# Local attention of the prompt: where the probabilities are multiplied by the inverse of their sum

**Trace summary.** How to read it: one execution, slowest core, us unless ns; L and a number is a source line. 1 busy time by engine, 2 the same in 40 slices (tenths; PEclk the granted TensorE clock), 3 DMA queues, 4 the chain that set the end, 5 groups by cost and what they waited for, 6 DMA issues and landing times. The chain is left out here.

```text
span 1882.4 us, 31485 instructions
## 1 busy us (share of the span) xinstructions
PE 1723.2 (92%) x13521; PEld 1623.6 (86%) x13521; DVE 828.4 (44%) x1251; ACT 620.8 (33%) x1071; POOL 589.5 (31%) x268
## 2 busy tenths in 40 slices
PE   6989888988999999999999997766998899999998
PEld 5988557986999999999998886555986899999998
DVE  4777285624521111135974443668654622121211
ACT  3343304533432222232422222245444433132312
POOL 1322102530444444443432221011531244444442
PEclk9999668998999999999999999778998999999999
DMA  4321122461433333322322111353353233333332
GB/s 119 92 80 40 40 26 68 124 202 59 127 99 91 90 91 93 97 82 80 96 72 68 45 46 38 96 157 90 102 190 123 69 90 94 95 93 90 90 91 90
DMA packets 294588, 170.64 MB, mean 91 GB/s; under 512 B 18863, under 2 KB 281183, under 8 KB 294298
## 3 DMA queue, kind: packets, MB, share of 16 engines
q1 hardware_dynamic: 253016, 123.85, 23.6%
q10 hardware_dynamic: 41434, 44.79, 7.8%
HBM read 155.91 MB, written 13.84 MB: 90 GB/s over the span
## 5 line engine op out<-in xcount | busy, mean ns | idle before, releaser
L464 POOL TENSOR_TENSOR w_lo<-w_raw,w_hi 128x1024 fp32r<-128x1024 f32 (+2 forms) x264 | 589.3, 2232 | 1275.9 <-ACT w_hi L453 1275.8
L453 ACT ACTIVATE w_hi<-w_raw 128x1024 fp32r<-128x1024 f32 (+2 forms) x264 | 254.5, 964 | 861.9 <-PE banks L392 812.9
L392 PE MATMUL banks<-xn_hi,w_hi 128*128 128x264 f32 (+2 forms) x1920 | 486.9, 291 | 2.8 <-DVE x L667 2.0
L392 PE MATMUL banks<-xn_lo,w_hi 128*128 128x264 f32 (+2 forms) x1920 | 477.2, 285 | 0.0
L392 PEld LDWEIGHTS banks<-xn_hi,w_hi 128*128 128x128 f32 (+1 forms) x1920 | 365.1, 190 | 9.4 <-issue 5.3
L392 PEld LDWEIGHTS banks<-xn_lo,w_hi 128*128 128x128 f32 (+1 forms) x1920 | 365.0, 190 | 1.4
L392 PE MATMUL banks<-xn_hi,w_lo 128*128 128x264 f32 (+2 forms) x1920 | 270.0, 285 | 1.9 <-POOL w_lo L464 1.9
L392 PE MATMUL banks<-hid_hi,w_hi 128*128 128x256 f32 (+1 forms) x1024 | 249.3, 284 | 0.0
L392 PEld LDWEIGHTS banks<-xn_hi,w_lo 128*128 128x128 f32 (+1 forms) x1920 | 242.5, 187 | 7.8 <-issue 3.8
L392 PE MATMUL banks<-hid_lo,w_hi 128*128 128x256 f32 (+1 forms) x1024 | 249.1, 283 | 0.0
L516 DVE TENSOR_TENSOR x<-banks,x 128x520 f32<-128x520 f32 x104 | 72.5, 697 | 339.3 <-PE banks L392 339.3
(11 more groups left out here) (490 smaller groups left out, 2423.9 us busy)
## 6 DMA issues: line engine op xcount, KB each, us to landing
w_raw<-in_ffn_w SPq DMA_DIRECT2D x128, 512.0 KB, 4.0
w_raw<-in_odd_w_in SPq DMA_DIRECT2D x36, 512.0 KB, 3.8
kc<-in_cache_mem_k ACTq DMA_DIRECT2D x16, 512.0 KB, 7.5
vc<-in_cache_mem_v ACTq DMA_DIRECT2D x16, 512.0 KB, 7.6
w_raw<-in_even_w_in SPq DMA_DIRECT2D x14, 512.0 KB, 3.8
w_raw<-in_odd_w_out SPq DMA_DIRECT2D x24, 256.0 KB, 2.8
w_raw<-in_mem_wk SPq DMA_DIRECT2D x8, 512.0 KB, 3.8
w_raw<-in_mem_wq SPq DMA_DIRECT2D x8, 512.0 KB, 3.9
```

The lines of the kernel that those rows point to most:

```text
L392: last = pe.matmul(out, (lo if part == "lo_hi" else hi)[:, kk, 0:m], (rl if part == "hi_lo" else rh)[:, row, c0:c1], start=kk == 0 and par ...
L453: act.activation(k.w_hi[n % RING][:, 0:t["nk"], 0:t["m"]], k.w_raw[n % RING][:, 0:t["nk"], 0:t["m"]], ACT.Copy).then_inc(k.w_hi_ready.s, 1)
L464: pool.tensor_tensor(k.w_lo[n % RING][:, view[0], view[1]], k.w_raw[n % RING][:, view[0], view[1]], k.w_hi[n % RING][:, view[0], view[1]]. ...
```

**Timings so far.**

- time, median of 3: 1882.11 us (1880.68 to 1886.02)
- profiled execution: 1884.25 us, span 1882.4 us
- busy: TensorE, VectorE, ScalarE, GpSimd: 92%, 44%, 33%, 31%
- the attention units: about 94 to 185 us
- 125 to 135 us: busy of TensorE, VectorE, ScalarE: 9.57, 8.99, 4.87 of 10 us
- projection matmuls in these tiles: one starts every 0.12 us
- last unit's stop of TensorE before its turn: 1.25 us

**Reference program.**

```python
def sink_probs(scores, valid, sink):
    s = jnp.where(valid, scores, NEG)
    m = jnp.maximum(jnp.max(s, axis=-1, keepdims=True), sink)
    p = jnp.exp(s - m)
    return p / (jnp.sum(p, axis=-1, keepdims=True) + jnp.exp(sink - m))

def swa_prompt(q, k, v, sinks):        # 512 tokens, 8 heads, 2 KV heads of 64
    ...                                # kk, vv: the block before and the own block
    scores = jnp.einsum('bnqkgd,bnskd->bnkgqs', qb, kk) * (SW_HEAD_DIM ** -0.5)
    ...
    valid = (band[None] & has_prev)[None, :, None, None]
    p = sink_probs(scores, valid, sink)
    o = jnp.einsum('bnkgqs,bnskd->bnqkgd', p, vv)
    return o.reshape(bsz, seq, SW_HEADS * SW_HEAD_DIM)

def swa_step(q, k, v, buf_k, buf_v, sinks):   # 8 new tokens, each with 128 cached keys
    ...
    p = sink_probs(scores, valid, sink)
    o = jnp.einsum('bkgts,bskd->btkgd', p, vv).reshape(bsz, t, SW_HEADS * SW_HEAD_DIM)
    ...
```

**Change tried.** The four multiplications of a unit's exponentials by the inverse of their sum move from VectorE (`dve_probs`) to ScalarE (`act_probs`, a copy with a scale per partition). VectorE keeps the sum and the reciprocal (`dve_inverse`). ScalarE's pieces for a tile are now in the order: probabilities of unit `u - 1`, its turned copy, exponentials of unit `u`. TensorE's turn moves from step 4 to step 3. The counter of the maxima now counts the inverses too. The pieces of the new tokens' attention are as before.

```diff
--- before.py
+++ after.py
@@ -1074,8 +1074,8 @@
         self.pt = k.small("swa_pt", [P, 2, 4, P])
         self.mx, self.m, self.nm, self.d, self.den, self.es, self.r = (
             [k.small(f"swa_{n}{i}", [P, 4]) for i in range(2)] for n in ("mx", "m", "nm", "d", "den", "es", "r"))
-        (self.scores, self.masked, self.max_ready, self.exps, self.probs, self.turned, self.pt_ready, self.pv,
-         self.pv_free) = (k.counter(f"swa_{n}") for n in ("scores", "masked", "max", "exps", "probs", "turned", "pt",
+        (self.scores, self.masked, self.max_inverse, self.exps, self.probs, self.turned, self.pt_ready, self.pv,
+         self.pv_free) = (k.counter(f"swa_{n}") for n in ("scores", "masked", "max_inverse", "exps", "probs", "turned", "pt",
                                                          "pv", "pv_free"))
 
     def unit(self, tiles, u):
@@ -1084,12 +1084,16 @@
         if u == 4:
             follow(tiles, t - 1, lambda dve, n: self.sample.dve_probs(dve))
         if u:
-            follow(tiles, t - 1, lambda dve, n: self.dve_probs(dve, u - 1), lambda act, n: self.act_turned(act, u - 1))
-            inside(tiles, t, 4, lambda pe: self.pe_turn(pe, u - 1))
+            follow(tiles, t - 1, lambda dve, n: self.dve_inverse(dve, u - 1), lambda act, n: self.act_probs(act, u - 1))
+            inside(tiles, t, 3, lambda pe: self.pe_turn(pe, u - 1))
             inside(tiles, t, 7, lambda pe: self.pe_values(pe, u - 1))
         if u < units:
             inside(tiles, t, 0, lambda pe: self.pe_scores(pe, u))
-            follow(tiles, t - 1, lambda dve, n: self.dve_max(dve, u), lambda act, n: self.act_exps(act, u))
+            follow(tiles, t - 1, lambda dve, n: self.dve_max(dve, u))
+        if u:
+            follow(tiles, t - 1, None, lambda act, n: self.act_turned(act, u - 1))
+        if u < units:
+            follow(tiles, t - 1, None, lambda act, n: self.act_exps(act, u))
         self.sample.unit(tiles, t, u)
         if u:
             follow(tiles, t - 1, lambda dve, n: self.dve_out(dve, u - 1))
@@ -1155,15 +1159,19 @@
         k.dve_link(dve.tensor_reduce(self.mx[i][:, :], self.s[i][:, :, :], AX.X, ALU.max))
         k.dve_link(dve.scalar_tensor_tensor(head(self.m), head(self.mx), 0.125, sink, ALU.mult, ALU.max))
         dve.tensor_tensor(head(self.d), sink, head(self.m), ALU.subtract)
-        dve.tensor_scalar(self.nm[i][:, :], self.m[i][:, :], -1.0, None, ALU.mult).then_inc(self.max_ready.s, 1)
-
-    def dve_probs(self, dve, u):
-        k, s, r = self.k, self.s[u % 2][:, :, :], self.r[u % 2][:, :]
+        dve.tensor_scalar(self.nm[i][:, :], self.m[i][:, :], -1.0, None, ALU.mult).then_inc(self.max_inverse.s, 1)
+
+    def dve_inverse(self, dve, u):
+        k, r = self.k, self.r[u % 2][:, :]
         dve.wait_ge(self.exps.s, u + 1)
         k.dve_link(dve.tensor_tensor(r, self.den[u % 2][:, :], self.es[u % 2][:, :], ALU.add))
-        k.dve_link(dve.reciprocal(r, r))
+        dve.reciprocal(r, r).then_inc(self.max_inverse.s, 1)
+
+    def act_probs(self, act, u):
+        s = self.s[u % 2]
+        act.wait_ge(self.max_inverse.s, 2 * u + 2)
         for h in range(4):
-            ins = dve.tensor_scalar(s[:, h, :], s[:, h, :], r[:, h:h + 1], None, ALU.mult)
+            ins = act.activation(s[:, h, :], s[:, h, :], ACT.Copy, scale=self.r[u % 2][:, h:h + 1])
         ins.then_inc(self.probs.s, 1)
 
     def dve_out(self, dve, u):
@@ -1174,7 +1182,7 @@
 
     def act_exps(self, act, u):
         i = u % 2
-        act.wait_ge(self.max_ready.s, u + 1)
+        act.wait_ge(self.max_inverse.s, 2 * u + 1)
         for h in range(4):
             act.activation(self.s[i][:, h, :], self.s[i][:, h, :], ACT.Exp, scale=0.125, bias=self.nm[i][:, h:h + 1],
                            accum_out=self.den[i][:, h:h + 1])
```

**Effect.** Run time stayed within half a per cent, down by 0.18%.

| | before | changed |
|---|---|---|
| time, median | 1882.95 us (20 runs) | 1878.93 us (20 runs, 1873.36 to 1883.18) |
| ratio to before | | 0.9982, 95% interval 0.9974 to 0.9990 |
| profiled execution, span | 1882.4 us | 1880.8 us |
| VectorE busy, ScalarE busy | 828.4, 620.8 us | 805.9, 634.2 us |

The change made the kernel faster by 0.18%, 4.0 us by the medians.

A forecast was written before the change was run, and what follows sets the result against it. TensorE sets the pace between 94 and 185 us, stopping 7.7 us for VectorE's probabilities. Terms 2.2 + 1.25 + 0.5 - 1.0 = 3 us gave 1879.2 us, range 1874.5 to 1883.5; within 0.3% had chance 0.77.

The forecast's parts named there:

- Ordinary units: Five units of the attention: TensorE's 0.43 us wait for the multiplications before the turn goes, 2.2 us in all.
- the 7.7 us that the forecast took for the most that could be won: TensorE's stops for VectorE's probabilities before the eight turns, 94 to 185 us: 7.7 us, the most to win directly.
- ScalarE's four copies at 1.5 us: Ordinary unit: four ScalarE copies of 256 columns take about 1.5 us, probabilities ready near 126.1, turn due about 126.8.
- the last unit: Last attention unit: the change gives back its 1.25 us.
- The first turn: First unit: probabilities near 102.6 against 103.8, one step less before the turn; about 0.5 us gained.
- The new tokens' tile: Fifth tile: new tokens' multiplication (2.45 us) precedes the inverse; turn starts later, a step more behind it; about 1.0 us lost.
- a falling clock: ScalarE about 1 us late for each earlier turn, longer stops lower TensorE's clock: about 1889 us; slower had chance 0.06.

**Why the prediction was right, and where one term missed.**

What was measured: moving the multiplications to ScalarE and the turn from step 4 to step 3 took the kernel from 1882.95 to 1878.93 us, ratio 0.9982. The forecast was 1879.2 us and no change over 0.3%. The total was right; one term of its sum, the loss in the tile with the new tokens' probabilities, was not.

**The main cause.** The gain comes from taking the multiplications away from a collision with GpSimd, not from relieving VectorE of work. Before, GpSimd's split of the next weights (2.40 us) and VectorE's four multiplications began 0.01 us apart, and the multiplications took 3.33 us. They stand at the ends of two chains that both start at 123.42 us, ScalarE's part of the split and VectorE's work on the projection:

```profile
123.42 1.06 ACT L453 ACTIVATE w_hi<-w_raw 128x1024 fp32r<-128x1024 f32 x1 [2.37 <-PE banks L392]
123.42 0.70 DVE L508 SCALAR_TENSOR_TENSOR proj<-banks,rstd 128x520 f32<-128x520 f32 x1
```

With GpSimd alone held back by about 1.3 us, and nothing moved to ScalarE, the same four took 1.14 us in every unit, TensorE's stops for them fell from 7.7 to 1.0 us, and the kernel took 1873.8 us, ratio 0.9949. That is more than the change itself gained, and about what its first half gains alone: with the multiplications on ScalarE and the turn left at step 4 the kernel took 1874.3 us, ratio 0.9957. The Trainium skill, page "SBUF — State Buffer", section "SBUF: two separate sides", says that VectorE and GpSimd share one pair of ports, which one instruction holds to its end while the other engine waits, and that on VectorE this concerns instructions in a two-port mode or with two inputs in SBUF. The trace agrees on the waiting, with single multiplications of up to 2543 ns beside the split and none above 355 ns without it; which of the two conditions the multiplications meet, no run shows.

**Ordinary units: no wait left, 0.43 us each.** Right in kind, a little small in size: ScalarE was done at 125.29, the turn's weight load came at 125.54 without a wait. The tiles became 0.65 to 0.69 us shorter. The stop that counts is that of the weight load, which comes ahead of the matmul. Before, it sat idle 0.64 us in such a unit, about what the tile gained, and 9.4 us in all, where the matmuls sat idle 7.7. So the 7.7 us that the forecast took for the most that could be won was too low; with GpSimd held back the tiles became 8.2 us shorter. The load's row in such a unit, and its stops in all:

```profile
127.94 0.86 PEld L1129 LDWEIGHTS banks<-const,swa_s 128*128 128x128 f32 x8 [0.64 <-DVE swa_s L1166]
```
```profile
PEld banks L1129 <- DVE swa_s L1166: 9.4, 8, 3.3
```

Five such tiles gave 3.3 us instead of the 2.2 forecast.

**ScalarE's four copies at 1.5 us.** They took 1.71, each as long as one of the exponentials of the same size (495 against 503 ns in the median). In ordinary units the slack of 0.25 us ahead of the turn just bore it. In the last unit it did not: a stop of 0.38 us stayed, and the tile gained 0.87 us instead of 1.25.

**The first turn: 0.5 us gained.** 0.39 was measured. The clock fell to 0.50 behind this stop before (3.07 us) and after (2.65 us), so the fall cost nothing against before, but it stayed.

**The new tokens' tile (the fifth of the attention's tiles): 1.0 us lost.** This term was mis-sized: the tile became 2.77 us longer. The turn came 0.48 us later in its tile (5.92 us behind its start against 5.44), and the step placed behind it added 0.72; that is 1.2 us, near the forecast. The other 1.57 us is the clock's. The chain of events was as said: the new tokens' piece is stalled by GpSimd, the inverse comes behind it, ScalarE behind that, and TensorE is reached one step sooner. Left out was what a stop of 2.46 us does. Behind it TensorE's granted clock was 0.50 for about 3 us, at its lower level of 1.2 GHz, where before, with a stop of 1.23 us, it stayed at full speed. The forecast had named a falling clock, but only for the case in which ScalarE is late in every unit, and its 1889 us for that case came without a sum. With the turn put back to step 4 in the changed kernel the stop was 1.71 us, the clock stayed at 1.00, the tile was 11.72 us long instead of 14.01, and the kernel took 1874.3 us, ratio 0.9957. The Trainium skill, page "TensorE: Matmul & The Clock Gate", section "HAM oscillation — how this bites in real kernels", describes matmuls that run at the low clock behind an idle stretch. The trace agrees, with 11 matmuls in 2 us there against 16 to 24 in the stretches of the tile without a stop and at full clock. The page's example has waits of about 3 to 5 us; here stops of 2.45 to 2.67 us were enough.

**Half of the change worked against it.** The earlier turn alone, with the multiplications left on VectorE, made the kernel slower: 1886.95 against 1882.54 us, ratio 1.0025. Here TensorE waited for VectorE at each turn, so the step ahead of the wait was free; moved behind it, it cost its full length, 0.72 us a tile. After the move to ScalarE this concerned only the three tiles that still had a stop, and in two of these the longer stop also met the lower clock. The order of the new tokens' piece on VectorE matters too: behind the prompt's inverse and maxima instead of ahead of them, the new tokens' tile had no stop left and took 9.77 us instead of 14.01, and the kernel 1876.6 us, ratio 0.9969.

**Why the total was near all the same.** Partly by luck, since errors of opposite sign met. In the trace, the ordinary tiles gave 1.1 us more than forecast, the last tile 0.4 and the first turn 0.1 less, and the new tokens' tile lost 1.8 more: -1.8 us in the profiled executions instead of -3.0. The medians say -4.0, a second set of runs of the changed kernel -5.2 (ratio 0.9969, 0.9957 to 0.9981). What makes up the difference between 1.8 and 4.0 or 5.2 us is not shown. Behind the attention's tiles, where no instruction was changed, the seven profiled executions of all these kernels took between 1688.2 and 1696.0 us, so a single execution can stray by more than the whole effect. That the quicker executions of the changed kernel lacked the clock's falls is a guess against which one trace speaks: with the new tokens' piece moved, the profiled execution was among the two quickest of its nine, and the clock had fallen behind its first stop of 2.65 us as well.

**What to carry to other kernels.**

When an operation takes three times its length, look for what runs beside it on GpSimd before moving it to another engine: delaying the neighbour by 1.3 us gained 8.8 us here, as much within the noise as moving the work to ScalarE (8.3 us with the turn left where it was), and it puts no work on ScalarE. Place a step that may have to wait as late as its consumers allow, with ready work ahead of it. And price a stop on TensorE by what the clock does behind it as well as by its length: in the traces, the stops of 2.65 and 2.46 us cost some 1.5 us each on top, against the same kernel with stops of 1.93 and 1.71 us.

**What the runs showed of the hardware.**

- It is not only the large operation that stalls: a VectorE operation on 64 by 1 elements with two inputs in SBUF took 2.24 us when GpSimd had started 0.16 us before it. The same operation took 0.15 us in the kernel before, where it began 0.01 us behind the split's start, and the multiplication right behind it took 2.45 us instead. An operation of 128 by 1024 that reads one input from the matmul banks took 1.23 us beside the same split, against 1.20 without it.
- In the attention's tiles of the seven traces TensorE's clock fell behind all seven stops of 2.45 us and more (3.80, 3.07, 2.67, 2.65 twice, 2.46 and 2.45 us). It stayed at full speed behind stops of 1.97, 1.93, 1.71 and 1.23 us, but fell behind one of 1.89 us, so the length of the stop alone does not decide it. In two kernels it fell to half in the third of the attention's tiles with no stop right ahead of it: with GpSimd held back, from about 118 us, and with the new tokens' piece moved, from about 120.5 us. In both it came within 4 us of the new tokens' sixteen matmuls with 8 columns each; the other five profiled executions have the same sixteen and no fall there. What decides it stays open.
